# Seven block products for eight: three of four slots of a gate projection, and 8 of 22 depth tiles of a down projection

**Profile.** How to read it: one execution, slowest core, us unless ns; L and a number is a source line. 1 busy time by engine, 2 the same in 40 slices (tenths; PEclk the granted TensorE clock), 3 DMA queues, 4 the chain that set the end, 5 groups by cost and what they waited for, 6 DMA issues and landing times.

```text
span 1676.2 us, 24927 instructions
## 1 busy us (share of the span) xinstructions
PE 1667.0 (99%) x9161; PEld 1452.9 (87%) x9161; DVE 1046.7 (62%) x1720; ACT 870.1 (52%) x1605; POOL 851.2 (51%) x816
## 2 busy tenths in 40 slices
PE   9999999999999999999999999999999999999998
PEld 7888888888888999988888888888888889999886
DVE  5668876543348888871146788755334588888642
ACT  4676754222356766752255667532233667767322
POOL 3434432433357888844344333433333678888432
PEclk9999999999999999999999999999999999999999
DMA  7422223222333333342352222322332423333422
GB/s 253 137 76 76 76 92 110 75 100 101 131 131 112 104 101 101 102 163 94 97 198 79 93 82 76 101 89 87 101 142 83 151 89 113 101 101 102 164 94 82
DMA packets 147323, 182.81 MB, mean 109 GB/s; under 512 B 3040, under 2 KB 130706, under 8 KB 146194
## 3 DMA queue, kind: packets, MB, share of 16 engines
q1 hardware_dynamic: 147090, 181.35, 32.0%
q10 hardware_dynamic: 128, 0.09, 0.0%
HBM read 170.92 MB, written 10.50 MB: 108 GB/s over the span
## 4 chain that ended last, share of the span: by engine, by line
PE 89%; DVE 4%; issue 3%; ACT 2%; POOL 2%; POOLq 0%; ACTq 0%
PE banks L1870 14%; PE banks L1869 14%; PE banks L1871 14%; PE banks L2105 7%; PE banks L2106 7%; PE banks L2110 7%; PE banks L1904 3%; PE banks L1905 3%; PE banks L1906 3%; PE banks L2185 2%; PE banks L2184 2%; PE banks L2186 2%; PE banks L1933 2%; PE banks L1960 2%; POOL w_lo L636 1%
## 5 line engine op out<-in xcount | busy, mean ns | idle before, releaser
L636 POOL TENSOR_TENSOR w_lo<-raw,w_hi 128x256 fp32r<-128x256 f32 x604 | 485.6, 838 | 744.0 <-ACT w_hi L738 744.0
L1869 PE MATMUL banks<-xg_hi,w_hi 128*128 128x512 f32 x768 | 300.7, 391 | 0.3 <-POOL w_lo L636 0.3
L1870 PE MATMUL banks<-xg_lo,w_hi 128*128 128x512 f32 x768 | 299.3, 390 | 0.0
L1871 PE MATMUL banks<-xg_hi,w_lo 128*128 128x512 f32 x768 | 298.9, 389 | 0.0
L1290 DVE TENSOR_TENSOR w_lo<-raw,w_hi 128x768 fp32r<-128x768 f32 (+2 forms) x110 | 90.1, 819 | 174.2 <-ACT w_hi L737 174.0
L1871 PEld LDWEIGHTS banks<-xg_hi,w_lo 128*128 128x128 f32 x768 | 144.2, 188 | 30.3
L1869 PEld LDWEIGHTS banks<-xg_hi,w_hi 128*128 128x128 f32 x768 | 144.3, 188 | 30.1 <-POOL w_lo L636 1.2
L1870 PEld LDWEIGHTS banks<-xg_lo,w_hi 128*128 128x128 f32 x768 | 144.3, 188 | 28.6 <-issue 0.2
L737 ACT ACTIVATE w_hi<-raw 128x768 fp32r<-128x768 f32 (+2 forms) x111 | 79.0, 712 | 171.2 <-PE banks L1871 85.2
L679 POOL TENSOR_TENSOR a_lo<-raw,a_hi 128x1024 fp32r<-128x1024 f32 x72 | 148.2, 2059 | 37.6 <-ACT a_hi L1056 37.6
L738 ACT ACTIVATE w_hi<-raw 128x1280 fp32r<-128x1280 f32 (+3 forms) x111 | 150.5, 1356 | 0.0
(11 more groups left out here) (241 smaller groups left out, 4042.2 us busy)
## 6 DMA issues: line engine op xcount, KB each, us to landing
raw<-in_w_in SPq DMA_DIRECT2D x55, 1024.0 KB, 5.0
raw<-in_w_up SPq DMA_DIRECT2D x44, 1024.0 KB, 5.0
raw<-in_w_br SPq DMA_DIRECT2D x16, 1024.0 KB, 4.8
raw<-in_w_down SPq DMA_DIRECT2D x12, 1024.0 KB, 4.9
x_spill<-x_res SPq DMA_DIRECT2D x4, 2048.0 KB, 7.5
x_res<-x_spill SPq DMA_DIRECT2D x4, 2048.0 KB, 9.2
raw<-in_w_out SPq DMA_DIRECT2D x8, 1024.0 KB, 4.7
raw<-in_w_down SPq DMA_DIRECT2D x8, 896.0 KB, 4.5
```

The source lines that it names most:

```text
L636: last = nc.gpsimd.tensor_tensor(w_lo[p_][:, k, :], raw[p_][:, k, :], f32(w_hi[p_][:, k, :]), ALU.subtract)
L1869: nc.tensor.matmul(out, w_hi[w][:, k, cols], x_hi[:, a, :], start=first and k == 0, stop=False)
L1870: nc.tensor.matmul(out, w_hi[w][:, k, cols], x_lo[:, a, :], start=False, stop=False)
L1871: mm = nc.tensor.matmul(out, w_lo[w][:, k, cols], x_hi[:, a, :], start=False, stop=last and k == kt - 1)
```

**Old kernel.**

| what | before |
|---|---|
| time, median of 3 | 1677.0 us (1676.86 to 1677.33) |
| time of the profiled execution | 1677.96 us |
| its span in the profile | 1676.2 us |
| TensorE (PE) matmul busy | 1667.0 us, 99% |
| TensorE weight load (PEld) busy | 1452.9 us, 87% |
| VectorE (DVE) busy | 1046.7 us, 62% |
| ScalarE (ACT) busy | 870.1 us, 52% |
| GpSimd (POOL) busy | 851.2 us, 51% |
| DMA | 182.81 MB, mean 109 GB/s |
| chain that ended last | PE 89%, DVE 4%, issue 3% |

**Task.**

```python
def trunk(x, ...):
    for l in range(DEPTH):                       # DEPTH = 2
        h = rmsnorm(x, g_mix[l])
        proj = h @ w_in[l]                       # seven parts of 1024 columns
        u_a, v_a, q, k, v_b, g_a, g_b = jnp.split(proj, SPLITS, axis=-1)
        y_a = spatial_gating(u_a, v_a, sgu_g[l], sgu_w[l], sgu_b[l])
        y_b = diff_attention(q, k, v_b, lam, lam_init, rel_bias, sub_g[l])
        br = jnp.einsum('nbsc,ncd->nbsd', jnp.stack([y_a, y_b], axis=0), w_br[l])
        merged = jax.nn.sigmoid(g_a) * br[0] + jax.nn.sigmoid(g_b) * br[1]
        x = x + merged @ w_out[l]
        x = x + conv_gated_mlp(rmsnorm(x, g_ffn[l]), w_up[l], conv_w[l], conv_b[l], w_down[l])
    return rmsnorm(x, g_final)
```

**Modification.** Slots 1 to 3 of the second gate projection in each layer, and depth tiles 7 to 14 of each of the four pairs in the first layer's down projection, are done by seven block products. The sums of activation blocks that this takes (`t_hi`, `t_lo` for the gate, `g_t_hi`, `g_t_lo` for the down projection) are made by VectorE in PSUM banks 6 and 7, rounded by ScalarE, and the rest is taken by VectorE. Sums of weight blocks are made and split for each block slot, in one set of buffers. The down projection now takes depth tiles 0 to 6 of all four pairs first (`slot_a`), and then for each pair a block (`slot_b`) and tiles 15 to 21 (`slot_c`); `x_res` takes each of the three parts by an addition of its own. The gate functions (`turn_sum`, `turned_hi`, `gate_adds`, `gate_round`, `gate_copy`, `gate_sums`, `gate_block`) are built as those of the down projection below. The reload of `x_res` in the output projection is issued later, `merged` is gone (its sums lie in `half_m`), and some hardware loops are unrolled.

```diff
 FSLOT = D_FF // CW
-DCH = [(0, 8), (8, 7), (15, 7)]
+DOWN_A, DOWN_B, DOWN_C = (0, 7), (7, 8), (15, 7)
...
+    def g_block(g, j, n):
+
+        k = DOWN_B[0] + 4 * j
+        return g[:, k:k + 4, SEQ * n:SEQ * (n + 1)]
+
+    def down_operand(q):
+
+        if q in (0, 3, 5):
+            return g_block(g_hi, int(q > 0), int(q == 5)), g_block(g_lo, int(q > 0), int(q == 5))
+        i = {1: 0, 2: 1, 4: 2, 6: 3}[q]
+        return g_t_hi[i], g_t_lo[i]
...
@@ -548,11 +634,12 @@
             for j in range(0, PAIRS):
                 load(S_M2, block_of(w_in, j * CW + COL_GA), off=2 * j)
                 load(S_M2 + 1, block_of(br, j * CW), off=2 * j)
-            sp.wait_ge(ya_lo_ok, l * 8 + 8)
-            sp.dma_start(x_res[:, :, :], x_spill.ap()).then_inc(reloaded, 16)
             for j in range(0, PAIRS // 2):
                 for n in range(2):
                     load(S_O + n, block_of(w_out, (2 * j + n) * CW), off=2 * j)
+                    if (j, n) == (0, 0):
+                        sp.wait_ge(proj_done, proj_n(l, S_M2, 1, 4 * (PAIRS - 1)))
+                        sp.dma_start(x_res[:, :, :], x_spill.ap()).then_inc(reloaded, 16)
             for i in range(0, FSLOT):
                 load(S_F + 2 * i, block_of(w_up, i * CW))
                 load(S_F + 2 * i + 1, block_of(w_up, i * CW + D_FF))
@@ -567,13 +654,13 @@
                 sp.dma_start(x_res[:, :, :], x_spill2.ap()).then_inc(reloaded2, 16)
 
             if l < DEPTH - 1:
-                for j in range(0, PAIRS // 2):
-                    for n in range(2):
-                        for c, kt in enumerate(DCH):
-                            s = S_D + 6 * j + 3 * n + c
-                            load(s, block_of(w_down, (2 * j + n) * CW, kt), n=kt[1])
-                            if s == S_D + 3:
-                                reload()
+                for j in range(PAIRS):
+                    load(slot_a(j), block_of(w_down, j * CW, DOWN_A), n=DOWN_A[1])
+                    if j == 2:
+                        reload()
+                for j in range(PAIRS):
+                    load(slot_b(j), block_of(w_down, j * CW, DOWN_B))
+                    load(slot_c(j), block_of(w_down, j * CW, DOWN_C), n=DOWN_C[1])
             else:
                 for g in range(2):
                     for c, (k0, n) in enumerate(OCH):
...
+            def g_turned_hi(i):
+                sc.wait_ge(g_t_made, G_STEPS[i])
+                nc.scalar.activation(g_t_hi[i][:, :, :], g_acc, ACT.Copy).then_inc(g_t_hi_ok, 1)
...
+            def down_round(j):
+                sc.wait_ge(proj_done, proj_n(l, slot_b(j) - 2, 1))
+                nc.scalar.activation(a1_hi[0][:, :, :], raw[0][:, :, 0:P], ACT.Copy).then_inc(down_hi, 1)
+                sc.wait_ge(down_add, 3 * j + 3)
+                nc.scalar.activation(s1_hi[0][:, :, :], down_stage, ACT.Copy).then_inc(down_hi, 1)
+                for i in range(3):
+                    if i == 2:
+                        sc.wait_ge(lo_vector, low_n(l, slot_b(j)))
+                    nc.scalar.activation(ds_hi[i][:, :, :], ds[i][:, :, :], ACT.Copy).then_inc(down_hi, 1)
+                nc.scalar.activation(a22_hi[0][:, :, :], raw[0][:, 4:8, P:2 * P], ACT.Copy).then_inc(hi_split, 2)
+
...
+
+            split(slot_a(2), n=DOWN_A[1])
+            g_turned_hi(0)
+            g_turned_hi(1)
+            split(slot_a(3), n=DOWN_A[1])
+            g_turned_hi(3)
+            g_turned_hi(2)
+            stage_down(0)
+            down_round(0)
             for j in range(PAIRS):
-                for c in range(len(DCH)):
-                    s = S_D + 3 * j + c
-                    if j + c:
-                        split(s + 1, n=DCH[(c + 1) % 3][1])
+                down_copy(j, 0)
+                split(slot_c(j), n=DOWN_C[1])
+                for n in (1, 2):
+                    down_copy(j, n)
+                if j + 1 < PAIRS:
+                    stage_down(j + 1)
+                    down_round(j + 1)
...
+                if j == 1:
+                    turn_sum(0)
+                if j == 3:
+                    turn_sum(1)
...
+            for j in range(PAIRS):
                 split(S_M2 + 1, off=2 * j)
+                if j == 0:
+                    for i in (3, 2):
+                        turn_sum(i)
+                        turned_lo(i)
+                else:
+                    for half in range(2):
+                        merge_low(j - 1, half)
+                    for n in range(2):
+                        gate_sums(j, n)
...
@@ -1723,19 +2020,112 @@
                             nc.vector.tensor_tensor(y_tok[:, t, 0:2 * CW], y_tok[:, t, 0:2 * CW],
                                                     gain_fin[:, 0:2 * CW], ALU.mult).then_inc(y_gain_ok, 1)
                 break
-            for j in range(PAIRS):
-                for c in range(len(DCH)):
-                    s = S_D + 3 * j + c
-                    if j + c:
-                        split(s + 1)
+
+            def g_turn_sum(i):
+
+                terms = {0: ((g_hi, 0, 1), (g_hi, 0, 0), (g_lo, 0, 1), (g_lo, 0, 0)),
+                         1: ((g_hi, 1, 1), None, (g_lo, 1, 1)),
+                         3: ((g_hi, 1, 0), None, (g_lo, 1, 0)),
+                         2: ((g_hi, 1, 1), (g_hi, 0, 1), (g_lo, 1, 1), (g_lo, 0, 1))}[i]
+                blocks = [None if t is None else f32(g_block(*t)) for t in terms]
+                at = G_STEPS[i] - len(blocks) + 1
+                if i == 0:
+                    ve.wait_ge(g_lo_ok, 16)
+                else:
+                    ve.wait_ge(g_t_lo_ok, G_ORDER.index(i))
+                nc.vector.tensor_tensor(g_acc, blocks[0], g_acc if blocks[1] is None else blocks[1], ALU.subtract)\
+                  .then_inc(g_t_made, 1)
+                ve.wait_ge(g_t_made, at + 1)
+                nc.vector.tensor_tensor(g_acc, g_acc, blocks[2], ALU.add).then_inc(g_t_made, 1)
+                if len(blocks) == 4:
+                    ve.wait_ge(g_t_made, at + 2)
+                    nc.vector.tensor_tensor(g_acc, g_acc, blocks[3], ALU.subtract).then_inc(g_t_made, 1)
+
+            def g_turned_lo(i):
+                ve.wait_ge(g_t_hi_ok, G_ORDER.index(i) + 1)
+                nc.vector.tensor_tensor(g_t_lo[i][:, :, :], g_acc, f32(g_t_hi[i][:, :, :]), ALU.subtract).then_inc(g_t_lo_ok, 1)
+
+            def add_a(j):
                 if j == 0:
                     ve.wait_ge(reloaded2, 16 * l + 16)
                 for half in range(2):
                     m = 2 * j + half
-                    ve.wait_ge(proj_done, proj_n(l, S_D + 3 * j + 2, half))
+                    ve.wait_ge(proj_done, proj_n(l, slot_a(j), half))
                     nc.vector.tensor_tensor(x_res[:, m, :], bank[2 * (j % 2) + half][:, :], x_res[:, m, :], ALU.add)\
-                      .then_inc(evacuated, 1)
-                    split_x(2 * l + 2, m, evac_n(l, down_evac(j, half)), par[:, C_NEXT + m:C_NEXT + m + 1])
+                      .then_inc(down_added, 1)
+
+            def down_adds(j):
+                r = raw[0]
+                a11, a12, a22 = r[:, 0:4, 0:P], r[:, 4:8, 0:P], r[:, 4:8, P:2 * P]
+                s2, s3, s4 = (t[:, :, :] for t in ds)
+                ve.wait_ge(down_staged, j + 1)
+                if j == 0:
+                    ve.wait_ge(gated_ok, (l + 1) * FSLOT * 2)
+                nc.vector.tensor_tensor(s3, a11, down_stage, ALU.subtract).then_inc(down_add, 1)
+                nc.vector.tensor_tensor(down_stage, down_stage, a22, ALU.add).then_inc(down_add, 1)
+                ve.wait_ge(down_add, 3 * j + 2)
+                nc.vector.tensor_tensor(s2, down_stage, a11, ALU.subtract).then_inc(down_add, 1)
+                ve.wait_ge(down_add, 3 * j + 3)
+                nc.vector.tensor_tensor(s4, a12, s2, ALU.subtract).then_inc(lo_vector, 1)
+                ve.wait_ge(down_hi, 5 * j + 2)
+                nc.vector.tensor_tensor(s1_lo[0][:, :, :], down_stage, f32(s1_hi[0][:, :, :]), ALU.subtract)\
+                  .then_inc(down_s1_low, 1)
...
+            def add_b(j):
+                for half in range(2):
+                    x = x_res[:, 2 * j + half, :].rearrange("p (r n) -> p r n", r=REQS)
+                    ve.wait_ge(proj_done, proj_n(l, slot_b(j), half))
+                    ve.wait_ge(down_added, added_a(j, half))
+                    nc.vector.tensor_tensor(x, down_half(half), x, ALU.add).then_inc(down_added, 1)
+
+            def add_c(j, half):
+                m = 2 * j + half
+                ve.wait_ge(proj_done, proj_n(l, slot_c(j), half))
+                ve.wait_ge(down_added, added_b(j, half))
+                nc.vector.tensor_tensor(x_res[:, m, :], bank[2 + half][:, :], x_res[:, m, :], ALU.add).then_inc(evacuated, 1)
+
+            def next_operand(m):
+                split_x(2 * l + 2, m, evac_n(l, down_evac(m // 2, m % 2)), par[:, C_NEXT + m:C_NEXT + m + 1])
+
+            split(slot_a(2))
+            g_turn_sum(0)
+            g_turned_lo(0)
+            add_a(0)
```

(175 more changed lines are left out.)

259 lines of the change are left out of this document (231 added, 28 removed).

**Outcome.** The edit cost 0.59% of the run time.

The changed kernel takes 1688.8 us (median of 5 runs, 1684.01 to 1688.99) where the kernel before takes 1677.16 us: 11.7 us more by the medians. Over all runs the ratio is 1.0059, 95% interval 1.0047 to 1.0071. The time lies above the range of the prediction (1672 to 1687).

What follows compares the result with a forecast made beforehand. TensorE was taken to bound the kernel, so only fewer columns or new waits move the end. The terms -8.4 + 1 + 12 + 1 gave +5 us, shaded to 1681 us, with 1672 to 1687 in 8 of 10 cases.

Steps and rivals of the forecast that it cites:

- a saving of 8.4 us: Gates and down projection: six replaced slots in the gates and four in the down projection save 0.84 us each.
- waits of 1 us in the gates: Gates: 1 us allowed for new waits, as VectorE and the others have about 20 us per pair of slots.
- 12 at the entry of the down projection: Down projection entry: TensorE waits for VectorE's queue at the third slot, first block and its second product, about 12 us.
- 1 at its exit: Start of the next layer: the late norm operands may cost 1 us.
- shaded to 4: Whole kernel: the sum of +5 us lowered to 1681 us, as VectorE may run faster than under its present contention.
- the sign: Whole kernel: slower, by a sum of +5 us; chances slower 0.45, within 0.2% 0.3, faster 0.25.
- 0.84 us for each of ten slots: Gates and down projection: 48 plain matmuls take 10.9 us, 84 block matmuls 10.1 us, saving 0.84 us per slot.
- hold up the third plain slot by 4 us: Down projection entry: VectorE frees the slot's bank about 743.8, TensorE is ready near 740, so it waits 4 us.
- the first block by 5 to 6: Down projection: VectorE's sums, rests and additions end near 769, TensorE's slot four near 763, a wait of 5 to 6 us.
- its second product by 2 to 3: Down projection, first block: its weight sums come later in VectorE's queue, so the second product waits 2 to 3 us more.
- 1.4 us for an operation of 1024 elements: Down projection entry: each VectorE operation of the first activation sum, and its rest, takes 1.4 us.
- the prediction's own way to a faster kernel: Down projection entry: sums at 1.2 us per operation and overlapping waits cost only 4 us, kernel about 1673 us; faster 0.25.

**Why the prediction was wrong.**

**The main cause.** The block products save what they should in both places. The loss is made at the two ends of the first layer's down projection: TensorE waits there 7.7 us for VectorE at the entry and 3.1 us for the next layer's operands at the exit, and behind each of the three places its clock is low for a while. The down projection takes 130.1 us instead of 120.0, and the stage behind it 369.6 instead of 362.9. With the gate part alone the kernel took 1672.7 us, 5.0 less than before; the down projection's part therefore costs 16.1 us. With VectorE's and ScalarE's queues reordered the kernel took 1677.0 us, and with six of the ten VectorE operations on the activation sums left out besides, 1672.2 us.

**Where the sum went wrong.** The prediction had a saving of 8.4 us and set against it waits of 1 us in the gates, 12 at the entry of the down projection and 1 at its exit; that is 5.6 us more, which it shaded to 4, or 1681 us. It had the sign right. In the trace the gates have no wait worth counting, the entry costs 13.5 us and the exit 6.7, which gives 11.8 where 11.7 were measured. So most of the miss is the exit (5.7 us); the entry has 1.5 of it and the shading 1.6, and the 1 us not needed in the gates counts the other way.

**The saving was right.** I had 0.84 us for each of ten slots, from 48 matmuls of 0.227 us against 84 of 0.12 us. The gate stages, three block slots each, went from 76.2 to 73.8 us and from 76.1 to 73.8; 2.5 us were forecast for each. In the down projection 3.4 us were forecast; with the queues reordered and six operations on the sums left out, 120.0 us became 117.8, with 0.8 us of waits still in it. The 1 us that I had allowed for waits in the gates was not needed.

**The mechanism at the entry was right, and its total came near by luck.** The prediction had VectorE's queue hold up the third plain slot by 4 us, the first block by 5 to 6, and its second product by 2 to 3. Measured: 3.35, 3.08 and 1.26 us. I had taken 1.4 us for an operation of 1024 elements, from a stretch of rests (the `lo` parts of `g`) in the second half of which GpSimd was at work; most of the sums took 1.23. That was the condition of the prediction's own way to a faster kernel (sums of 1.2 us, an entry of 4 us, 1673 us), and the waits were still 7.7 us. Waits that were 4 us too long and a clock that was left out nearly cancel: 12 us forecast, 13.5 measured.

**The first step that failed: a wait was priced at its own length.** The sum of -8.4 + 1 + 12 + 1 has no term for the clock. In the changed kernel the granted clock of the stretches of 10 us at the waits is 0.92 and 0.73, 0.79 and 0.87, 0.73 and 0.93. Matmuls of 512 columns start 0.42 us apart there, not 0.227, the lower of the two levels, 1.2 in place of 2.4 GHz. At the entry this is most of the 5.8 us that the waits leave unexplained; at the exit it is 2.5 us, the difference between two kernels that had 3.2 and 3.1 us of the same wait, one with a clock of 1.00 and one with 0.73. With the wait of 3.1 us at the first block taken away, by moving three rests back in VectorE's queue, the clock there stayed at 1.00 and the kernel took 1681.9 us.

The Trainium skill, page "TensorE: Matmul & The Clock Gate", section "Part 1: The HAM clock gate (the "warmup" mystery)", has the same two levels, with the lower one after idleness, and says that the moment of the turn to the higher one varies from run to run. On the levels this case's trace agrees: 0.42 against 0.227 us. A variation from run to run shows too: five runs of the changed kernel took 1684.01 to 1688.99 us, with mean granted clocks of 0.997 to 0.993.

**The second step that failed, and the larger: the exit was put at 1 us.** The prediction named the cause, the late operands of the next norm, but gave no working for their price. It cost 6.7: 3.1 us of waits, 2.5 of the clock, and 1.1 that I cannot place. The activation sums lie in the memory of the next norm's operands, so these can be made only behind the last block; then ScalarE alternated operands and squares, the squares waited for GpSimd, and GpSimd was at a weight split of 4.27 us. Three of VectorE's operations on these operands then took 4.62 us, 1.5 us each in the mean, beside GpSimd's sums of squares; in the kernel before such an operation took 0.75 us there. With only the order of the squares changed the kernel took 1683.7 us and this stage 364.1.

**What stays open.** 1.2 us of the exit remain in the three kernels with the squares moved back (364.1 us or 364.0 against 362.9); 0.7 of them are waits, and the rest is not explained. Why some waits of about 3 us are followed by the low clock and one is not was not shown. Reordering the queues was not enough to win: work that is put back returns as a wait for a later product (2.0 us for the last product of the first block). How the sums could be spread over an earlier stage was not tried.

**What to carry to other kernels.**

Where one engine is 99% busy, count what a replacement needs from the others at its entry and exit, in the order of their queues, and not by their shares: VectorE was 68% busy over the span of the changed kernel, and yet TensorE waited 7.7 us for it at the entry of the down projection. Price a wait of TensorE of about 3 us at its length and up to 2.8 us more, for the low clock behind it: of seven such waits in these traces five cost 2.2 to 2.8 us in this way by the starts of the matmuls, one 1.7 us, and one nothing. Try the parts of a change that stand in different places apart; here one of two parts won 5.0 us and the other lost 16.1.

**What the runs showed of the hardware.**

The clock also fell where no single gap of TensorE was long: at the exit of the down projection three gaps of 0.68, 1.25 and 1.18 us within 5 us were followed by a granted clock of 0.73. In the kernel with three rests moved back in VectorE's queue gaps of the same sum, 3.2 us, were followed by none.

Loads and block products did not bring the fall by themselves. With the queues reordered a burst of loads of 359 GB/s (0.96 of the DMA engines busy) passed with a granted clock of 1.00, and in the gates the block products ran at 1.00 in the changed kernel.

VectorE's rests of 1024 elements go with what GpSimd does. In the seven traces 58 rests ran with GpSimd idle all along and took 1.21 to 1.22 us each. 64 ran with GpSimd at work all along: 46 of them took 1.75 to 2.32 us, the others 1.22 to 1.25. Three of them together took 5.68 us in the changed kernel with GpSimd at work for about half of that time, and 6.53 us with the queues reordered, in a stretch in which GpSimd was busy all 10.00 of 10 us. Both inputs of a rest lie in SBUF. The first operation of an activation sum, where it too reads two SBUF blocks, took 1.76 us with GpSimd at work and 1.23 us with GpSimd idle; operations of a sum with one input in PSUM took 1.22 to 1.23 us either way. No run took GpSimd's work away by itself.
